# A decoder block's FFN norm: the root moved from the rows to the router logits and the gather's one-hot, router weights held stationary in four column groups

### What is the reference?

```python
def rmsnorm(x, gain):
    y = xf * lax.rsqrt(jnp.mean(xf * xf, axis=-1, keepdims=True) + EPS)
    return y * gain
...
x = x + merged @ w_out[l]
x = x + moe_ffn(rmsnorm(x, norm_ffn[l]), w_router[l], b_router[l], w_gu[l], b_gu[l], w_down[l], b_down[l])
...
# moe_ffn
logits = (xt @ w_router) + b_router
top_val, top_idx = lax.top_k(logits, TOP_K)          # 4 of 32
gates = jax.nn.softmax(top_val, axis=-1)
# every token's row goes through its four experts (clamped SwiGLU, 1024 -> 2x1024 -> 1024),
# the results are weighted by gates and summed
```

### Which lines change?

The gain alone is now multiplied onto the PSUM stream (`weigh`), in the four halves as they come, without waiting for the root. The root enters later, as a factor of the logits and as the value of the one-hot that gathers the rows. The router takes the 128 x 32 pieces of its weights as the stationary operand, piece j into column group j % 4, with the tokens moving; the result is four partial sums on 128 partitions, which VectorE copies to SBUF and one matmul with a 128 x 32 stack of identities sums and turns back to tokens by experts. The router of the first tile and its sum stand inside the last output half, and two of the runs of `keep_warm` are gone.

```diff
             def h2_transposes(r):
                 dst = banks(2 * r, 2 * r + 2).rearrange("p (j t) -> p j t", j=NJ)
+                pe.wait_ge(h2_ready, 2 * r + 2)
                 for j in range(NJ):
-                    if j % 4 == 0:
-                        pe.wait_ge(h2_ready, 2 * r + j // 4 + 1)
...
                 pe.wait_ge(h2T_ready[r], 2)
                 for j in range(NJ):
-                    last = mm(psum[:, 2 * r, 0:NE], h2T[:, j, r * P:(r + 1) * P],
-                              wr_sb[:, j * NE:(j + 1) * NE], start=(j == 0), stop=(j == NJ - 1))
-                last.then_inc(router_mm, 1)
+                    rows = slice((j % 4) * NE, (j % 4 + 1) * NE)
+                    last = mm(psum[rows, 2 * r, 0:P], wr_sb[:, j * NE:(j + 1) * NE], h2T[:, j, r * P:(r + 1) * P],
+                              start=(j < 4), stop=(j >= 4), skip_group_check=True)
+                last.then_inc(parts_mm, 1)
+
+            def router_sum(r):
+                pe.wait_ge(parts_ready, r + 1)
+                mm(psum[:, 2 * r + 1, 0:NE], router_parts[:, r, :], expert_ident, start=True,
+                   stop=True).then_inc(router_mm, 1)
...
+                    if (r, half) == halves[-1] and m == 2:
+                        router(0)
+                    if (r, half) == halves[-1] and m == 4:
+                        router_sum(0)
                 last.then_inc(out_mm, 1)
                 if (r, half) == halves[-2]:
                     h2_transposes(0)
-            router(0)
-            keep_warm(2, 1)
             h2_transposes(1)
-            keep_warm(3, 1)
             router(1)
-            keep_warm(6, 3)
+            router_sum(1)
+            keep_warm(6, 0)
...
@@ ScalarE
-                act.wait_ge(out_mm, n + 1)
+                act.wait_ge(h2_ready, n + 1)
                 f(sig_a[:, n * 512:(n + 1) * 512], psum[:, 4 + n, :], ACT.Square, scale=D ** -0.5,
                   accum_out=ms[:, n:n + 1]).then_inc(squares, 1)
...
@@ VectorE
-            def norm_ffn_half(r, half):
-                tiles = slice(4 * half, 4 * half + 4)
-                stream = banks(4 + 2 * r, 6 + 2 * r).rearrange("p (q j) -> p j q", j=NJ)
-                gain = va_region[:, :].rearrange("p (q j) -> p j q", j=NJ)
-                v.scalar_tensor_tensor(h2[:, r, tiles], stream[:, tiles], rs[:, r:r + 1], gain[:, tiles],
-                                       ALU.mult, ALU.mult).then_inc(h2_ready, 1)
+            def weigh(r, half):
+                q = slice(half * 64, half * 64 + 64)
+                dve.wait_ge(out_mm, 2 * r + half + 1)
+                v.tensor_tensor(h2[:, r, :, q], psum[:, 4 + 2 * r + half, :].rearrange("p (q j) -> p j q", j=NJ),
+                                va_region[:, half * 512:(half + 1) * 512].rearrange("p (q j) -> p j q", j=NJ),
+                                ALU.mult).then_inc(h2_ready, 1)
+            def copy_parts(r):
+                dve.wait_ge(parts_mm, r + 1)
+                v.tensor_copy(router_parts[:, r, :], psum[:, 2 * r, 0:P]).then_inc(parts_ready, 1)
...
-                link(v.tensor_tensor(r_logits[:, r, :], psum[:, 2 * r, 0:NE], router_b, ALU.add))
+                dve.wait_ge(rs_ready, NT + r + 1)
+                link(v.scalar_tensor_tensor(r_logits[:, r, :], psum[:, 2 * r + 1, 0:NE], rs[:, r:r + 1], router_b,
+                                            ALU.mult, ALU.add))
...
-            for r in range(NT):
-                dve.wait_ge(rs_ready, NT + r + 1)
-                norm_ffn_half(r, 0)
-                norm_ffn_half(r, 1)
-                dve.wait_ge(h2T_mm, r + 1)
-                v.tensor_copy(h2T[:, 0:4, r * P:(r + 1) * P], ...)
-            for r in range(NT):
-                route(r)
+            weigh(0, 0)
+            weigh(0, 1)
+            weigh(1, 0)
+            copy_h2T(0)
+            copy_parts(0)
+            route(0)
+            weigh(1, 1)
+            copy_h2T(1)
+            copy_parts(1)
+            route(1)
...
-                last = v.tensor_scalar(pick[:, r, :], iota[:, 0:SLOTS], pos[:, r, 0:1], None, ALU.is_equal)
+                last = v.tensor_scalar(pick[:, r, :], iota[:, 0:SLOTS], pos[:, r, 0:1], rs[:, r:r + 1], ALU.is_equal,
+                                       ALU.mult)
```

More of the change, by code:

```diff
@@ L231, in build @@
         choice_g = work0[:, 256:512].rearrange("p (r k e) -> p r k e", r=NT, k=TOP_K)
+        router_parts = work0[:, 512:512 + NT * P].rearrange("p (r t) -> p r t", r=NT)
         merge_a, merge_b = work0[:, 0:256], work0[:, 256:512]
@@ L270, in build @@
                              "router_exp", "sel_ready", "pos_mm"))
+        parts_mm, parts_ready = sem("parts_mm"), sem("parts_ready")
         items_ready, items_mm, table_ready, n_items_ready = (
@@ L1145, in _, with copy_h2T @@
             dve.wait_ge(ffn_gain_in, 16)
-            def norm_ffn_half(r, half):
-                tiles = slice(4 * half, 4 * half + 4)
-                stream = banks(4 + 2 * r, 6 + 2 * r).rearrange("p (q j) -> p j q", j=NJ)
-                gain = va_region[:, :].rearrange("p (q j) -> p j q", j=NJ)
-                v.scalar_tensor_tensor(h2[:, r, tiles], stream[:, tiles], rs[:, r:r + 1], gain[:, tiles],
-                                       ALU.mult, ALU.mult).then_inc(h2_ready, 1)
+            def weigh(r, half):
[4 more added lines that the diff above has]
+                                ALU.mult).then_inc(h2_ready, 1)
+            def copy_h2T(r):
+                dve.wait_ge(h2T_mm, r + 1)
+                v.tensor_copy(h2T[:, 0:4, r * P:(r + 1) * P],
+                              psum[:, 2 * r, :].rearrange("p (j t) -> p j t", j=4)).then_inc(h2T_ready[r], 1)
+            def copy_parts(r):
+                dve.wait_ge(parts_mm, r + 1)
+                v.tensor_copy(router_parts[:, r, :], psum[:, 2 * r, 0:P]).then_inc(parts_ready, 1)
             def route(r):
                 dve.wait_ge(router_mm, r + 1)
-                link(v.tensor_tensor(r_logits[:, r, :], psum[:, 2 * r, 0:NE], router_b, ALU.add))
+                dve.wait_ge(rs_ready, NT + r + 1)
+                link(v.scalar_tensor_tensor(r_logits[:, r, :], psum[:, 2 * r + 1, 0:NE], rs[:, r:r + 1], router_b,
+                                            ALU.mult, ALU.add))
                 link(v.max(r_top[:, r, :], r_logits[:, r, :]))
@@ L1167, in _ @@
             v.memset(sel_pad[:, NT * NE:], 0.0)
-            for r in range(NT):
-                dve.wait_ge(rs_ready, NT + r + 1)
-                norm_ffn_half(r, 0)
-                norm_ffn_half(r, 1)
-                dve.wait_ge(h2T_mm, r + 1)
-                v.tensor_copy(h2T[:, 0:4, r * P:(r + 1) * P],
-                              psum[:, 2 * r, :].rearrange("p (j t) -> p j t", j=4)).then_inc(h2T_ready[r], 1)
-            for r in range(NT):
-                route(r)
+            weigh(0, 0)
[8 more added lines that the diff above has]
+            route(1)
             dve.wait_ge(sel_ready, NT)
@@ L1228, in _ @@
                     last = v.tensor_scalar(pick[:, r, :], iota[:, bass.ds(s0_next, SLOTS)],
-                                           pos[:, r, bass.ds(e_next, 1)], None, ALU.is_equal)
+                                           pos[:, r, bass.ds(e_next, 1)], rs[:, r:r + 1], ALU.is_equal,
+                                           ALU.mult)
                 last.then_inc(pick_ready, 1)
```

### What did one profiled run look like?

How to read it: one execution, slowest core, us unless ns; L and a number is a source line. 1 busy time by engine, 2 the same in 40 slices (tenths; PEclk the granted TensorE clock), 3 DMA queues, 4 the chain that set the end, 5 groups by cost and what they waited for, 6 DMA issues and landing times.

```text
span 1204.5 us, 14941 instructions
## 1 busy us (share of the span) xinstructions
PE 1130.1 (94%) x5904; PEld 510.0 (42%) x5904; DVE 320.7 (27%) x561; ACT 221.5 (18%) x296; POOL 30.6 (3%) x27
## 2 busy tenths in 40 slices
PE   8989999999999999999999999999999999999996
PEld 6878999653333333333333333333333333333332
DVE  4597756341111111111211111111111111111112
ACT  4335423021111111111111111111111111111111
POOL 1040001100000000000000000000000000000000
PEclk9999999999999999999999999999999999999999
DMA  7734356639999999999999999999999999999994
GB/s 256 222 134 157 120 165 260 272 150 374 423 430 429 428 428 429 429 429 428 428 429 429 428 428 430 428 429 428 428 429 429 428 428 430 428 429 428 428 429 192
DMA packets 47626, 443.40 MB, mean 368 GB/s; under 512 B 4440, under 2 KB 8056, under 8 KB 23032
## 3 DMA queue, kind: packets, MB, share of 16 engines
q1 hardware_dynamic: 46264, 439.78, 87.9%
q10 hardware_dynamic: 1344, 3.35, 0.9%
HBM read 441.68 MB, written 1.44 MB: 368 GB/s over the span
## 4 chain that ended last, share of the span: by engine, by line
PE 65%; DMA 22%; DVE 9%; ACT 2%; issue 2%; SPq 0%; POOL 0%; DVEq 0%; ACTq 0%; POOLq 0%
PE psum L742 29%; DMA ring<-in_w_gu 19%; PE psum L776 14%; PE psum L705 3%; PE psum L677 2%; DVE hg L1250 2%; PE psum L755 2%; PE psum L424 2%; PE psum L419 2%; PE psum L420 2%; DVE hg L1247 1%; DMA rel_rows<-hg 1%; DVE hg L1245 1%; PE psum L764 1%; ACT hg L931 1%
## 5 line engine op out<-in xcount | busy, mean ns | idle before, releaser
L742 PE MATMUL psum<-ring,hg 128*64 128x512 f32 x2048 | 459.4, 594 | 3.5 <-DMA ring<-in_w_gu 3.2
L742 PEld LDWEIGHTS psum<-ring,hg 128*64 128x64 f32 x2048 | 143.3, 137 | 306.4 <-issue 281.1
L776 PE MATMUL psum<-ring,hg 128*64 128x512 f32 x1024 | 233.8, 598 | 8.0 <-ACT hg L931 8.0
L776 PEld LDWEIGHTS psum<-ring,hg 128*64 128x64 f32 x1024 | 67.8, 136 | 130.7 <-issue 115.1
L929 ACT ACTIVATE hg<-hg 128x512 f32<-128x512 f32 x32 | 20.1, 629 | 500.5 <-DVE hg L1244 500.5
L1241 DVE COPY qk_region<-psum 128x512 f32<-128x512 f32 x32 | 22.1, 692 | 243.4 <-PE psum L705 243.4
L1235 DVE TENSOR_SCALAR idx_region<-cst,tiny 128x128 f32 x64 | 19.3, 344 | 250.2 <-PE psum L776 248.7
L1244 DVE TENSOR_SCALAR hg<-psum 128x512 f32<-128x512 f32 x32 | 22.1, 692 | 235.3 <-PE psum L742 235.3
L419 PE MATMUL psum<-hT_r,slot_r 128*128 128x256 f32 x288 | 73.9, 293 | 5.0 <-DVE qk_region L1031 5.0
L420 PE MATMUL psum<-x_r,slot_r 128*128 128x256 f32 x288 | 72.4, 288 | 0.0
L719 PE MATMUL psum<-hg 64*128 64x512 f32 x264 | 65.6, 615 | 0.3 <-ACT hg L937 0.3
(11 more groups left out here) (237 smaller groups left out, 785.6 us busy)
## 6 DMA issues: line engine op xcount, KB each, us to landing
ring<-in_w_gu SPq DMA_DIRECT2D x128, 2048.0 KB, 20.6
ring<-in_w_down SPq DMA_DIRECT2D x64, 2048.0 KB, 18.1
ring<-in_w_in SPq DMA_DIRECT2D x11, 2048.0 KB, 8.2
ring<-in_w_out SPq DMA_DIRECT2D x2, 2048.0 KB, 14.0
ring<-in_w_up_a SPq DMA_DIRECT2D x1, 2048.0 KB, 12.4
ring<-in_w_up_b SPq DMA_DIRECT2D x1, 2048.0 KB, 7.7
ring<-in_w_in SPq DMA_DIRECT2D x1, 1184.0 KB, 8.9
x_sb<-in_x SPq DMA_DIRECT2D x2, 512.0 KB, 5.3
```

Source lines behind the costliest of these rows:

```text
L742: last = mm(psum[half * 64:half * 64 + 64, b, :], xgT_sb[:, a:a + SLOTS], slot_gu(c, b, half)[:, jj], start=(j == 0), stop=(j == NJ - 1), ...
L776: last = mm(psum[half * 64:half * 64 + 64, 2, :], actT_sb[:, a:a + SLOTS], slot4(s)[:, k, half * 512:(half + 1) * 512], start=(m == 0), st ...
```

### What were the times without the change?

| | |
|---|---|
| time, median of 3 runs | 1206.82 us (1206.48 to 1208.69) |
| profiled execution, its time | 1206.7 us |
| its span | 1204.5 us |
| TensorE busy (matmul) | 1130.1 us, 94% |
| VectorE busy | 320.7 us, 27% |
| ScalarE busy | 221.5 us, 18% |
| GpSimd busy | 30.6 us, 3% |
| chain that ended last | TensorE 65%, DMA 22%, VectorE 9% |
| DMA of one core | 443.40 MB, mean 368 GB/s |

### Faster or slower?

The edit hardly moved the run time (-0.22%).

The changed kernel takes 1205.78 us (median of 20 runs, 1204.52 to 1207.43) against 1208.42 us of the kernel before (20 runs, 1205.89 to 1211.89). The ratio is 0.9978 with a 95% interval of 0.9971 to 0.9986: faster by 0.22%, 2.6 us. The profiled execution took 1204.99 us with a span of 1202.1 us, before 1206.7 and 1204.5.

The account below looks back on a forecast made before the run. The weight stream was taken to bound the expert loop. Ahead of it, 0.5 us earlier and 0.3 less against 0.8 added gave net 0.0; with a likeliest gain of 0.4 us the forecast was 1206.4 us, range 1205.0 to 1207.7.

Parts of the forecast that it names:

- likeliest gain: Router section: 0.4 us gained if a weighting pass takes 0.7 us, as plain 512-element passes do, rather than 1.1.
- the gain ahead of the loop reaches the end one for one: Expert loop: bound by the weight stream, unchanged inside, so any gain before its start at 267.13 us arrives whole.
- What leaves and what stays on the path: Last output matmul to second router: root leaves; weighting pass 1.1, transposes 1.1, copy 0.7, handovers 0.2 stay: 3.1 us.
- The price of a router in column groups: Each router: 1.7 us for its records, from one-column weights with starts 0.22 us apart; 32-column groups not much quicker.
- the other case: Routers: if the column groups load and stream at 1.0 us per router, another 1.4 us is gained.
- net 0.0: Router section: second router 0.5 us earlier and 0.3 shorter, but copy, summing matmul and handovers add 0.8.
- The strongest way to slower: Router section and loop start: without filler matmuls TensorE's granted clock falls in the gaps, about 1209.6 us.

### Why was the prediction nearly right, and where it was not?

The forecast was 1206.4 us, within 1205.0 to 1207.7, with a chance of 0.89 that the time changes by less than 0.2% and 0.07 that it falls by more. The kernel takes 1205.78 us, inside the range, and is faster by 0.22% (0.14 to 0.29%): just over the bound, on the side that was given 0.07.

That the time lies in the range is in part luck. The forecast put the likeliest gain at 0.4 us, for a weighting pass that might take 0.7 us, and the pass took 1.08; the gain came from elsewhere. And it started from the three runs known then, with a median of 1206.82 us, where twenty gave 1208.42: 0.4 us under that would have been 1208.0 us, outside the range.

**The main cause.** The kernel is 2.6 us faster because the router section ahead of the expert loop is 1.8 us shorter. The rest, by what the runs with more and with less filler show, is a fall of TensorE's clock in that section, which some two in five executions of the kernel before have and the changed kernel is nearly always spared. For the first: the stretch from the last output half to the loop took 20.31 us in place of 22.09. Taking the root off the rows gave 2.44 us and cost 0.18 where it is applied later. Putting the first router inside the last output half cost 0.99. The second router with its copy and sum gave 0.51. The sum is -1.78. The full gain needs both parts. With the old router form, which needs no copy and no sum, the root's part alone kept half of it, at 1206.87 us beside 1208.25 for the kernel before. With all router pieces in one column group the kernel took 1208.34 us, and with the root back on the rows 1209.33 us, part of it a fall of the clock; neither is better than the kernel before.

**That the gain ahead of the loop reaches the end one for one: right.** The weight stream sets the loop's pace, 1.01 of the DMA engines before and after, and the loop to the end took 937.4 and 937.3 us.

**What leaves and what stays on the path: right.** From the end of the output matmuls to the second router 3.1 us were forecast and 3.0 measured: weighting pass 1.08 (1.1), transposes 1.10 (1.1), copy 0.70 (0.7). The multiply by the root in logits and one-hots was put at nothing and took 0.18 us.

**The price of a router in column groups: wrong, and this is the step that failed.** It was taken as 1.7 us for sixteen records, from a matmul with one weight column, whose starts lay 0.22 us apart, with the words that the 32-column groups would not be much quicker. They took 0.64. (The forecast did name the other case, 1.0 us per router and another 1.4 us gained, but did not take it for likely.) That matmul was alone in the array, so its row priced the length of one matmul and not what four groups do side by side: with all pieces in one group the records took 1.94 us, as the row says, and spread over four groups 0.64. As an estimate, with one record at 0.29 us, the mean of a 128x128 one on the page before, the starts are (1.94 - 0.29) / 15 = 0.11 us apart in one group and on average (0.64 - 0.29) / 15 = 0.023 in four. In the trace the four groups' records start within 0.02 us of each other, and the next four 0.11 to 0.13 us after them. The error counted twice, as 1.9 forecast and 0.99 measured for the delay of the last output half, and as 2.5 and 1.50 from the second router to the logits: 1.9 us together, which with the 0.18 for the root's multiplies and 0.1 us on the way to the second router turns the "net 0.0" of the forecast's main sum into the measured gain of 1.8. The profile before held the right price: its output projection, 128 columns of weights, took 6.88 us for 16 records of 512 columns, 0.43 each, and its expert loop, with 64 columns that alternate between two halves of the array, 7.09 us for 32 such records, 0.22 each. Two groups already ran side by side there.

The Trainium skill, in "TensorEngine Tiling (Array Packing)", section "Performance Considerations", advises for a moving side of 32 columns to swap it with the stationary one and to tile four column groups; its section "Overview" gives up to 4 times for it. By that, as an estimate, the sixteen records would take at best a quarter of the one-group time, 0.5 us. The trace agrees that the groups overlap, and shows a third: 0.64 us for 1.94.

**The strongest way to slower: the mechanism was real, but on the other kernel.** The forecast feared that without the filler matmuls the granted clock would fall and cost some 3 us. It stayed at 1.00 through this section in both profiles of the changed kernel, and only one of its 32 runs, 1207.43 us, is as slow as a run with the fall would be (1209 less the 1.8 us of shorter path). (That the clock was 1.00 "all through" before, as the forecast says, holds for this section; over the first 35 us of that profile it was 0.90.) It is the kernel before whose runs lay in two clumps, with 33 of 78 above 1209 us. With eight more filler matmuls in its gaps none of 12 was, and the median fell to 1206.98 us; with five fewer all of 11 were, the median rose to 1210.23 us, and the profile showed a granted clock of 0.50 (1.2 GHz) for some 10 us and 3.3 us of extra path, of which about 0.7 us is slow filler that stood in front of the position matmuls. That gives the size: leaving the runs above 1209 out, the kernel before has medians of 1207.39 to 1207.57 us, 1.6 to 2.2 us over the 1205.78 and 1205.39 of the changed one, which agrees with the path's 1.8; the remaining 0.7 to 1.0 us is what those runs add to the median. The one profile at hand before the forecast was of an execution from the lower clump, and the three runs given with it were all under 1209.

The Trainium skill, in "TensorE: Matmul & The Clock Gate", section "Why this matters for your kernels", says that idle gaps between bursts of matmuls send the clock back to its lower level. The trace agrees where the root was back on the rows: 1.00 us of TensorE work in four, then 0.50. With five fewer filler matmuls it fell with no idle gap over 1.3 us.

**What stays open.** No profile of the unaltered kernel before with the fall was caught; that its upper clump is this fall rests on the two filler variants and on the mean clock of those runs (0.989 against 0.992), and that mean also holds the start of the kernel, where the clock differs between executions. And why the changed kernel is nearly always spared isn't shown. It is not that its TensorE is busier: from 252 to 256 us it is busy for 2.06 us and the kernel before for 2.95, both at 1.00. The old router form fell in its one profile, the form with 128 moving columns in one group did not in its own; one profile each doesn't settle whether the form of the router matters for the clock.

### What carries over to other kernels?

Price a matmul by a row that uses the array in the same way: the same width of weights, and alone or with neighbours in other column groups. A narrow moving operand made stationary and spread over four column groups ran its records in a third of the time (0.64 us against 1.97), and after the copy and the summing matmul that it needs (0.8 us with their handovers) 0.5 us of that was left on the path. Where the question is one or two microseconds, look at the spread of the runs before trusting one profile; adding and removing filler matmuls is a cheap test of whether the clock makes the spread. Filler costs nothing while it ends before the next input is ready; where the clock fell, the same twelve records took 2.9 us in place of 1.6 and held up the work behind them by 0.7.

### What did the runs show of the hardware that was not expected?

- Matmuls in different 32-column groups ran side by side: sixteen fp32 records of 128x128 with 32-column weights took 0.64 us in four groups and 1.94 in one. In one group the narrow weights were no cheaper than 128-column weights with 32 moving columns (1.94 and 1.97).
- With the granted clock at 0.50 for the whole of a router, the four-group records took 1.08 us instead of 0.64 and the old form 3.62 instead of 1.97.
- The clock fell to 0.50 for some 10 us with no idle gap of TensorE over 1.3 us before it (the kernel before with five fewer filler matmuls, 1210.23 us). With eight more in the gaps the clock stayed at 1.00 in the profile and the path as it was (from the last output half to the loop 22.07 us), and the kernel took 1206.98 us beside 1209.22 for the kernel before.
